# Products of ones in TensorE's waits, and the first expert's bias products, totals and gather regrouped

### What does this kernel compute?

```python
def hybrid_layer(h, ...):
    xn = rms_norm(h, ln1_w)
    proj = xn @ w_in
    a_qkv, gq, gk, gv, gog, glr, merge = jnp.split(proj, list(IN_OFFSETS), axis=-1)
    o_a = dilated_mixer(a_qkv)
    o_b = gla_mixer(gq, gk, gv, gog, glr, w_gk2, b_gk2, gla_norm_w)
    gate_a, gate_b = jnp.split(jax.nn.sigmoid(merge), 2, axis=-1)
    mixed = gate_a * (o_a @ w_proj_a) + gate_b * (o_b @ w_proj_b)
    h = h + mixed @ w_out
    h = h + moe_ffn(rms_norm(h, ln2_w), w_router, b_router, w_up, b_up, w_down, b_down)
    return h

def moe_ffn(h, ...):   # top-4 of 32 experts
    logits = xt @ w_router + b_router
    top_val, top_idx = lax.top_k(logits, 4)
    gate = softmax(top_val)
    # for each expert e, on the tokens that chose it:
    #   hu = xb @ w_up[e] + b_up[e]            (1024 -> 2048)
    #   act = x_glu * sigmoid(1.702 * x_glu) * (x_lin + 1)
    #   y += gate * (act @ w_down[e] + b_down[e])
```

### Which lines change?

It does five things. 36 products of ones (128x128, bf16) are issued on TensorE between the first transposes of x and the wait for the first projection. In the router, two products of ones with 512 columns of `bias_p` are issued ahead of `logits(4)`, and one ahead of the wait for the second one-hot matrix; nobody reads their results. The first expert's four bias products are issued behind the first six tiles of the gather of t = 0, ahead of the wait for the second half's choice. The two products of the expert totals go from ahead of `up` to between its chunk 0 and chunk 1. And the first part of the gather that VectorE copies has two tiles (what chunk 0 needs) instead of four, the second six.

```diff
--- before.py
+++ after.py
@@ -1076,10 +1076,11 @@
             choose_slots(1)
             dve.wait_ge(ln2P_in, 16)
             for half, ready in enumerate((xin_half_ps, xin_ps)):
-                tiles = slice(half * 4, half * 4 + 4)
+                tiles, count = slice(half * 2, 2 + half * 6), 2 + half * 4
                 dve.wait_ge(ready, 1)
-                dve.tensor_tensor(xin[:, 0, tiles, :], ps[(4, 2)[half]][:, 0:256].rearrange("p (k s) -> p k s", k=4),
-                                  ln2P[:, tiles].unsqueeze(2).broadcast_to([P, 4, CAP]), ALU.mult)\
+                dve.tensor_tensor(xin[:, 0, tiles, :],
+                                  ps[(4, 2)[half]][:, 0:count * CAP].rearrange("p (k s) -> p k s", k=count),
+                                  ln2P[:, tiles].unsqueeze(2).broadcast_to([P, count, CAP]), ALU.mult)\
                    .then_inc((xin_half_ok, xin_ok)[half], 1)
             for t in range(TT):
                 dve.wait_ge(hi_ok, t + 1)
@@ -1217,6 +1218,9 @@
                 pe.wait_ge(xs_ok, t + 1)
                 for j in range(2):
                     transposed(xs, t, j, 2 + 2 * t + j).then_inc(xT_ps, 1)
+            pe.wait_ge(const_ok, 2)
+            for n in range(36):
+                mm(ps[1][:, 0:P], ones[:, :], ones[:, :], True, True)
             pe.wait_ge(x_low_ok, 4)
 
             def product(dst, lhsT, rhs, first, last):
@@ -1424,12 +1428,30 @@
 
             for u in range(U_PA, U_WO):
                 (branch_a if u < U_PB else branch_b)(u)
+            def half_bank(bank, half):
+                return ps[bank][half * CAP:half * CAP + CAP, :]
+
+            def bias(bank, n, first):
+                for half in range(2):
+                    mm(half_bank(bank, half), pickL[:, n, :],
+                       bias_p[:, first + half * 512:first + half * 512 + 512], True, False)
+
+            def up_bias(m):
+                bias(0, m % UNROLL, 0)
+                bias(1, m % UNROLL, D)
+
+            def keep_warm(count):
+
+                for _ in range(count):
+                    mm(ps[7][:, :], ones[:, :], bias_p[:, 0:512], True, True)
+
             def first_gather(t, tiles):
 
                 for k in tiles:
                     first = (k // 2) * 2 * P + k % 2
-                    ins = mm(ps[(4, 2)[k // 4]][:, (k % 4) * CAP:(k % 4) * CAP + CAP], h_sb[:, t, first:first + 2 * P - 1:2], sel0[:, t, :],
-                             t == 0 and k % 4 == 0, t == 1)
+                    at_col = (k if k < 2 else k - 2) * CAP
+                    ins = mm(ps[4 if k < 2 else 2][:, at_col:at_col + CAP], h_sb[:, t, first:first + 2 * P - 1:2],
+                             sel0[:, t, :], t == 0 and k in (0, 2), t == 1)
                 return ins
 
             for u in range(U_WO, UNITS - 1):
@@ -1456,20 +1478,21 @@
             mm(ps[3][:, 0:E], before[:, :], taken_b[:, 0, :], True, True).then_inc(count_ps, 1)
             logits(3)
             h_transposed(4)
+            keep_warm(2)
             logits(4).then_inc(lg_ps, 1)
 
             pe.wait_ge(sel0_ok, 1)
             first_gather(0, range(0, 6))
+            pe.wait_ge(pick_ok, 2)
+            up_bias(0)
             pe.wait_ge(taken_ok, 2)
             mm(ps[3][:, E:2 * E], before[:, :], taken_b[:, 1, :], True, False)
             mm(ps[3][:, E:2 * E], ones[:, :], taken_b[:, 0, :], False, True).then_inc(count_ps, 1)
             first_gather(0, range(6, KT))
+            keep_warm(1)
             pe.wait_ge(sel0_ok, 2)
-            first_gather(1, range(0, 4)).then_inc(xin_half_ps, 1)
-            first_gather(1, range(4, KT)).then_inc(xin_ps, 1)
-            for t in range(TT):
-                ins = mm(ps[3][:, 2 * E:3 * E], ones[:, :], taken_b[:, t, :], t == 0, t == 1)
-            ins.then_inc(count_ps, 1)
+            first_gather(1, range(0, 2)).then_inc(xin_half_ps, 1)
+            first_gather(1, range(2, KT)).then_inc(xin_ps, 1)
 
             def gather():
 
@@ -1498,25 +1521,20 @@
                         if piece == 1:
                             ins.then_inc(scat_ps, 1)
 
-            def half_bank(bank, half):
-                return ps[bank][half * CAP:half * CAP + CAP, :]
-
-            def bias(bank, n, first):
-                for half in range(2):
-                    mm(half_bank(bank, half), pickL[:, n, :],
-                       bias_p[:, first + half * 512:first + half * 512 + 512], True, False)
-
             def chunk_landed(i, n):
                 pe.wait_ge(chunk_in[n % PLACES], i * (16 * TURN_CHUNKS // PLACES) + 16 * (n // PLACES + 1))
 
             def up(i, m, first, first_of_all=False):
 
 
-                bias(0, m % UNROLL, 0)
-                bias(1, m % UNROLL, D)
+                if not first_of_all:
+                    up_bias(m)
                 for c in range(UP_CHUNKS):
                     chunk_landed(i, first + c)
-                    if first_of_all and c == 2:
+                    if first_of_all and c == 1:
+                        for t in range(TT):
+                            ins = mm(ps[3][:, 2 * E:3 * E], ones[:, :], taken_b[:, t, :], t == 0, t == 1)
+                        ins.then_inc(count_ps, 1)
                         pe.wait_ge(xin_ok, 1)
                     w = chunk_at[(first + c) % PLACES]
                     for s in range(2):
@@ -1568,7 +1586,6 @@
                 down(i, u, last)
 
             pe.wait_ge(xin_half_ok, 1)
-            pe.wait_ge(pick_ok, 2)
             up(0, 0, 0, first_of_all=True)
             pe.wait_ge(sel_ok, TT)
             for t in range(TT):
```

### What did one profiled run look like?

How to read it: one execution, slowest core, us unless ns; L and a number is a source line. 1 busy time by engine, 2 the same in 40 slices (tenths; PEclk the granted TensorE clock), 3 DMA queues, 4 the chain that set the end, 5 groups by cost and what they waited for, 6 DMA issues and landing times.

```text
span 1281.4 us, 17653 instructions
## 1 busy us (share of the span) xinstructions
PE 1158.5 (90%) x7447; PEld 609.5 (48%) x7447; DVE 455.1 (36%) x775; ACT 240.6 (19%) x334; POOL 12.6 (1%) x31
## 2 busy tenths in 40 slices
PE   5999999999999999888888888888888888888885
PEld 5998988999833333333333333333333333333321
DVE  5563547567523223322222222233222222222324
ACT  4443446453400101000000000010000000000101
POOL 2000000000000000000000000000000000000000
PEclk8999999999899999999999999999999999999998
DMA  8553333468699999999999999999999999999993
GB/s 254 197 198 136 131 137 143 147 228 329 263 389 428 426 428 428 429 428 429 429 429 428 430 428 428 429 429 428 428 429 429 429 429 429 428 428 429 426 428 149
DMA packets 57101, 456.94 MB, mean 357 GB/s; under 512 B 6404, under 2 KB 8600, under 8 KB 32456
## 3 DMA queue, kind: packets, MB, share of 16 engines
q1 hardware_dynamic: 56472, 454.30, 85.7%
q10 hardware_dynamic: 592, 2.10, 0.5%
HBM read 455.34 MB, written 1.05 MB: 356 GB/s over the span
## 4 chain that ended last, share of the span: by engine, by line
PE 48%; DMA 47%; DVE 3%; ACT 1%; issue 1%; SPq 0%; DVEq 0%; ACTq 0%
PE ps L1203 47%; DMA ring<-in_w_up_dram 36%; DMA arena<-in_w_up_dram 11%; DVE w_split L753 0%; DMA h_sb<-in_x_dram 0%; PE ps L1310 0%; PE ps L1553 0%; ACT w_split L500 0%; PE ps L1213 0%; PE ps L1486 0%; DVE h_sb L1118 0%; DVE h_sb L1197 0%; DVE x_split L760 0%; DVE arena L898 0%; PE ps L1413 0%
## 5 line engine op out<-in xcount | busy, mean ns | idle before, releaser
L1203 PE MATMUL ps<-ring,arena 128*64 128x512 f32 x2304 | 516.8, 596 | 66.9 <-DMA ring<-in_w_up_dram 66.9
L1203 PEld LDWEIGHTS ps<-ring,arena 128*64 128x64 f32 x2304 | 158.3, 137 | 396.1 <-issue 266.4
L1203 PE MATMUL ps<-arena 128*64 128x512 f32 (+3 forms) x928 | 201.2, 551 | 22.6 <-DMA arena<-in_w_up_dram 21.7
L1126 DVE TENSOR_SCALAR arena<-ps 128x512 f32<-128x512 f32 x32 | 22.1, 692 | 502.6 <-PE ps L1203 502.6
L753 DVE TENSOR_TENSOR w_split<-ring,w_split 128x2048 fp32r<-128x2048 f32 x48 | 109.9, 2291 | 114.4 <-ACT w_split L500 114.2
L1203 PE MATMUL ps<-x_split,w_split 128*128 128x256 f32 x1152 | 143.7, 287 | 5.4 <-DVE x_split L760 5.4
L1203 PEld LDWEIGHTS ps<-x_split,w_split 128*128 128x128 f32 x1152 | 141.6, 195 | 6.2 <-DVE x_split L760 5.8
L1203 PEld LDWEIGHTS ps<-arena 128*64 128x64 f32 (+1 forms) x928 | 76.7, 146 | 135.7 <-issue 89.5
L682 ACT ACTIVATE arena<-arena 128x512 f32<-128x512 f32 x32 | 20.2, 631 | 565.7 <-DVE arena L1126 565.7
L500 ACT ACTIVATE w_split<-ring 128x2048 fp32r<-128x2048 f32 x48 | 91.5, 1907 | 56.0 <-PE ps L1203 50.8
L1118 DVE TENSOR_TENSOR h_sb<-ps,h_sb 128x512 f32<-128x512 f32 x132 | 84.8, 683 | 2.0 <-PE ps L1203 2.0
(11 more groups left out here) (213 smaller groups left out, 615.3 us busy)
## 6 DMA issues: line engine op xcount, KB each, us to landing
ring<-in_w_up_dram SPq DMA_DIRECT2D x96, 2048.0 KB, 34.8
ring<-in_w_down_dram SPq DMA_DIRECT2D x47, 2048.0 KB, 35.3
arena<-in_w_up_dram SPq DMA_DIRECT2D x32, 2048.0 KB, 34.8
ring<-in_w_in_dram SPq DMA_DIRECT2D x18, 2048.0 KB, 7.9
arena<-in_w_down_dram SPq DMA_DIRECT2D x16, 2048.0 KB, 35.3
ring<-in_w_proj_b_dram SPq DMA_DIRECT2D x2, 2048.0 KB, 7.8
ring<-in_w_out_dram SPq DMA_DIRECT2D x2, 2048.0 KB, 12.1
ring<-in_w_in_dram SPq DMA_DIRECT2D x2, 1024.0 KB, 8.9
```

The lines of the kernel that those rows point to most:

```text
L1126: dve.tensor_scalar(glu_c, ps[0][:, :], LIMIT, None, ALU.min).then_inc(glu_ok, 1)
L1203: return pe.matmul(dst, lhsT, rhs, start=start, stop=stop, skip_group_check=True)
```

### What were the times without the change?

| what | before |
|---|---|
| median of three runs | 1283.15 us |
| profiled execution: time, span | 1283.11 us, 1281.4 us |
| TensorE busy | 1158.5 us, 90% of the span |
| VectorE busy | 455.1 us, 36% |
| ScalarE busy | 240.6 us, 19% |
| DMA mean rate, whole span | 357 GB/s |
| DMA rate from 500 to 1240 us | 428 GB/s |
| chain that ended last | PE 48%, DMA 47%, DVE 3%, ACT 1% |

### Faster or slower?

New time over old: 0.9973, so close to no change.

The kernel now takes 1278.85 us, median of 14 executions (1277.08 to 1283.64), against 1283.03 us before, median of 14 (1282.05 to 1284.01). The ratio is 0.9973, with a 95% interval of 0.9961 to 0.9984: 4.2 us faster.

The account below looks back on a forecast made before the run. The weight stream, restarting once chunk 0 is used, was taken to set the end. Start and router summed to 2.5 + 4.4 = 6.9 us at best, 0.8 + 1.5 = 2.3 partly held; likeliest 4.7, so 1278.4 us (1275.6 to 1282.0).

Parts of the forecast that it names:

- the path: From the first expert on, the weight stream sets the end; chunk 0 ending earlier ends the kernel earlier by as much.
- the mechanism: TensorE's clock, at half near the first projection and in the router, is held at full or its fall put off.
- a clock wholly held: Start and router both gain fully: 2.5 + 4.4 = 6.9 us at best.
- one partly held: Start and router both gain only in part: 0.8 + 1.5 = 2.3 us.
- The start: Ahead of the first projection, 36 products avoid or put off the clock's fall near 17.1 us: 0.8 to 2.5 us saved.
- The router: At full clock, gather products end at 345.9 us and chunk 0 at 349.4, 4.4 us earlier.
- one middle case: In the router, small gather products or waits let the clock fall for a part: 1.5 to 3 us remain.
- going into a wait: In the router's gather, the four biases, 1.06 us at half clock, sit in a wait; counted within the 4.4 us.
- The slower way: Clock falls as before; the product ahead of the second one-hot and the others' overrun delay chunk 0 some 0.6 us: 1283.8 us.

### Why was the prediction right, and where it missed?

The forecast was 1278.4 us with a range of 1275.6 to 1282.0; the median is 1278.85 us, against 1283.03 us before (ratio 0.9973). The direction, the path and the mechanism were right. That the number came so near is in part luck: 4.7 us was taken near the middle between a clock wholly held and one partly held, and the measured 4.2 us is the median of executions that mostly hold it and some that do not.

**The main cause, as the runs show it.** TensorE's clock stays at full through the first expert's gather and chunk 0, in the profiled execution and, by their times, in most others. In the profiled ones the stretch from the first half's choice to the restart of the weight stream fell from 14.81 to 10.86 us. It is the clock and not the shorter path: the old kernel with the bias products issued a second time inside the gather and the three router products of ones added, nothing moved or taken away, went from 1282.4 to 1279.6 us (ratio 0.9981, 0.9972 to 0.9990), and its profile shows 11.30 us for that stretch.

**What bounds the kernel.** The forecast said that the stream restarts when chunk 0 has been used, and that all won ahead of it is kept. That holds: the restart came 4.90 us earlier and the end of the span 4.4 us. The missing half microsecond was not foreseen. 0.3 us of it is that the third load came only 4.60 us earlier, with the totals now ahead of chunk 1: the third load follows the first by 7.2 us in all four profiles of kernels with the totals there and by 6.9 us in the other six. The rest is within the 1.3 us by which the stream's length differs between profiles.

**The start.** The forecast gave 0.8 to 2.5 us, with the fall of the clock perhaps only put off. In the profiled execution it was put off, from 17.1 to 19.3 us, and the dense part ended 0.95 us earlier: it took 0.70 us less, just under the lower bound, where 1.7 us less at half clock would give 0.85; and it began 0.25 us earlier, which the products do not explain, as that start lies between 18.57 and 19.27 us from profile to profile. In another execution, of the kernel with two more router products, the clock did not fall behind the start's products and the dense part took 2.26 us less. So both ends of the estimate occur, near enough. With the products at the start, the dense part ended at 336.92 to 338.49 us in three profiles, and without them at 338.61 to 339.63 in seven. With the 36 products alone the kernel took 1281.88 us against 1282.58 (ratio 0.9990, 0.9981 to 0.9999).

**The router.** The forecast took 4.4 us for the router and the first chunk at full clock. Measured in the profiled execution: 3.95 us. The term was too large by 0.45 us: it had 10.4 us from the first choice to the restart, and there are 10.86. The 16 gather products take 0.13 us each instead of the 0.11 it reckoned, chunk 0 takes 3.7 us and not 3.5, and the product of ones ahead of the second one-hot matrix runs to just past it (342.86 to 343.24 us; the matrix is there at 343.16). The forecast read the fall of the clock before at 341.6 us; the windows give 341.4, which changes nothing in the sum.

**The step that failed: what holds the clock, and how it fails.** The forecast treated a partly held clock as one middle case worth 1.5 to 3 us, "if the gather's small products or the waits still let the clock fall for a part". Such a middle is rare: ten of the 14 executions are at 1277.1 to 1279.1 us, three at 1283.3 to 1283.6, and one at 1281.4. Nearly all have the whole router gain or next to none, and the median of 4.2 us is that of a mixture. Nor did the forecast say which part of the change holds the clock. With the three router products alone it fell all the same, inside the gather, at 345.0 us instead of 341.4, and the kernel took 1282.4 us (ratio 0.9998). With the bias products moved alone, 3 of 12 executions were under 1280 us. In all, 12 of 35 executions were under 1280 us with bias products between the gather's products, and 34 of 43 with the router's products of ones as well, while 0 of 111 were without bias products there. The forecast gave the bias products credit for going into a wait. At full clock that wait exists: with the three router products alone TensorE idled 0.63 us there, and the bias products take 0.62. At half clock it does not: with the changed order and no product of ones, the profiled stretch took 14.98 us, not less than 14.81. But going into the wait spares at most 0.44 us, the difference between 11.30 us with the old order at full clock and 10.86 with the new. The larger worth of the bias products, which the forecast did not see, is that only with them there did executions come under 1280 us. Whether that is because they are 512 columns wide or because they fill that wait is open: no run filled it with narrow products, and none put wide ones elsewhere in the gather.

**The slower way.** The forecast named it at 1283.8 us: the clock falls just as before. Three of 14 executions of the changed kernel look like that case, at 1283.3 to 1283.6 us, with a mean clock of 0.989; none of them was profiled.

**What it left out.** The last expert's down products take 7.03 us at full clock and up to 8.73 us when the clock falls there, and the tail behind the stream is 34.0 to 35.7 us long for that reason. The profiles of before and after both have the fall (8.73 and 8.52 us), so this is a part of the spread between executions, up to 1.7 us, and not of the gain.

**What stays open.** No profile was taken of an execution under 1280 us with the bias products inside the gather but without the router's products of ones; that the clock held in them is argued from their times and their mean clock. It was 0.993 in one and 0.995 to 0.997 in the other eleven, and no execution of the kernel before whose clock is recorded was above 0.993. In the three profiles of such kernels the clock had fallen before the bias products began. Why an execution falls to one group or the other was not steered by any run.

The Trainium skill (TensorE: Matmul & The Clock Gate, Part 1: The HAM clock gate) states that the default state is throttled and activity releases it, and that the number of slow products differs from execution to execution of one kernel, with the moment at which the kernel starts. The traces agree with the second: in the kernels without the start's products, which do the same work there, the half pace ended between 23 and 25 us. That the two groups of times, 4 to 5 us apart in one and the same kernel, come from this as well is a guess that no run here tested.

### What carries over to other kernels?

Where TensorE's products are short and waits stand between them, ask of each stretch whether it ran at half clock, and what that costs on the path; here 4 us hung on it, more than on any move of the same work. What helped here is a set of wide products in the waits ahead of the stretch and inside it. Three added products that left a wait of 0.63 us inside the gather open only put the fall off, to the middle of the gather, and won nothing to speak of; with wide products in that wait as well, 34 of 43 executions kept the clock, by their times. Time more than a handful of executions and look at their groups: a median of three could have said 1277 or 1283 us for this kernel.

### What did the runs show of the hardware?

- In these profiles, being busy did not bring the clock back at once. In the kernel before, the gather's 64-column products and their weight loads kept TensorE busy without a pause from 341.0 to 347.8 us; the clock fell at 341.4 us, behind two waits of 0.48 and 0.52 us, and stayed at half. In each profile with half clock there it came back only within chunk 0, whose products have 512 columns. And in the kernel with the router's products of ones alone it fell within 344 to 346 us, where TensorE was busy for 2.00 of 2.00 us, behind 1.37 of 2.00 us at 342 to 344.
- The record of the granted clock can lack a change. In the profile of the kernel with the changed order and no product of ones it says 1.00 from 16 us on, but 6 or 7 projection products ran in each microsecond from 20 to 25 us and 11 from 25 us: the products were at half pace. The Trainium skill (TensorE: Matmul & The Clock Gate, Part 1, on the caveats of the clock's trace events) warns that these events are unreliable, and here the trace agrees. The count of like products in a microsecond is the surer sign.
- The clock at the first products is not what the record says either. The 36 products of ones took 2.17 us in the changed kernel's profile, 2.68 us in that with two more router products and 2.94 us in the kernel before with these 36 added alone. At their fastest 19 of them ran in a microsecond, at which pace 36 take 1.9 us. So a part of them ran slower, under a record of 1.00; in the last case 12 ran from 14 to 15 us and 18 from 15 to 16.
